# Fox attention kernel: first weights issued ahead of memsets, values ahead of the gates, four score banks with scores three steps ahead

### What is the reference?

```python
def fox_conv_layer(h, w_in, f_bias, conv_w, w_out):
    proj = h @ w_in
    q, k, v, f_logit, u_b, u_c, u_x = jnp.split(proj, cuts, axis=-1)
    a_out = forgetting_attention(heads(q), heads(k), heads(v), f_logit + f_bias)
    b_out = short_gated_conv(u_b, u_c, u_x, conv_w)
    return jnp.concatenate([a_out, b_out], axis=-1) @ w_out

def forgetting_attention(q, k, v, f_logit):
    c = cumsum(log_sigmoid(f_logit), axis=1)
    s = q @ k.T * scale + c[t] - c[s]            # causal
    return softmax(s) @ v

for layer in range(DEPTH):
    h = rms_norm(x, norm_mix[layer])
    x = x + (fox_conv_layer if layer % 2 == 0 else hgrn2_layer)(h, ...)
    x = x + swiglu(rms_norm(x, norm_ffn[layer]), ...)
return rms_norm(x, final_norm)
```

### What does the change do?

Five edits. The ring opens with one transfer only, which waits for x's rows 1 and not 3 of the first tile and is asked for in front of the fox layer's memsets; the rest of the ring is pumped behind them, and the memsets of the value buffers go in front of those of the rows. In the first layer the two value products of tile 1 are issued in front of the gate projection. `pump` takes banks 5 and 6 in turn. Scores take banks 0, 1, 2 and 7. Scores are issued three steps ahead.

```diff
             def _pump(self):
-                while self.i_issue < len(self.plan):
+                while self.i_issue < (len(self.plan) if self.open else 1):
...
-                          reads=[x_res[(3, 7, 3, 7)[i]][(0, 1, 2, 3)[i]]] if i < 4 else [], writes=res + [ring_sem_res[k]])
+                          reads=[x_res[(1, 7, 3, 7)[i]][(0, 1, 2, 3)[i]]] if i < 4 else [], writes=res + [ring_sem_res[k]])
...
-                b = 5 + nbank[0] % 3
+                b = 5 + nbank[0] % 2
...
-            for h in (0, 1):
-                fixed_rows(h)
-            for p in (0, 1):
-                fixed_ones(p)
             fq = qk_items(0)
             fv = v_items(0)
             wq0 = W.get(("ab_qk", gl, 0), ab_qk_d[ai, 0], NKC, 256)
+            for p in (0, 1):
+                fixed_ones(p)
+            for h in (0, 1):
+                fixed_rows(h)
+            if not W.open:
+                W.open = True
+                if not T.plan:
+                    W._pump()
...
                 if t == 2:
                     rd.need(3)
+                    if rd.ahead:
+                        v_mm(1, 0)
+                        v_mm(1, 1)
                     f_all()
                     f_scan()
+                    if rd.ahead:
+                        v_evac(1)
             W.release(wq0)
             late()
-            v_mm(1, 0)
-            f_split()
-            v_mm(1, 1)
-            v_mm(2, 0)
+            if rd.ahead:
+                v_mm(2, 0)
+                f_split()
+            else:
+                v_mm(1, 0)
+                f_split()
+                v_mm(1, 1)
+                v_mm(2, 0)
             v_mm(2, 1)
-            v_evac(1)
+            if not rd.ahead:
+                v_evac(1)
...
-            sbanks = [0, 1, 2]
+            sbanks = [0, 1, 2, 7]
...
-                sbk = sbanks[si % 3]
+                sbk = sbanks[si % 4]
...
-            emit_s(0)
-            emit_s(1)
+            for si in range(3):
+                emit_s(si)
...
-                if si + 2 < len(steps):
-                    emit_s(si + 2)
-                sbk = sbanks[si % 3]
+                if si + 3 < len(steps):
+                    emit_s(si + 3)
+                sbk = sbanks[si % 4]
```

More of the change, by code:

```diff
@@ L240, in __init__ @@
                 self.late = []
+                self.open = False
             def _place(self, nbytes):
```

### What did one profiled run look like?

One profiled execution on the slowest core, in us unless ns is written; L12 is line 12 of the kernel. 1 busy time (PEld: TensorE's weight loads), 2 busy tenths in 40 slices (PEclk: granted clock), 3 DMA queues, 4 the chain that ended last, 5 costly groups with the idle time before them and its releaser, 6 DMA issues.

```text
span 3444.5 us, 46312 instructions; the slowest of 8 cores (3440.7 to 3444.5 us)
## 1 busy us (share of the span) xinstructions
PE 3257.6 (95%) x16889; PEld 1581.6 (46%) x17210; DVE 1390.4 (40%) x2009; ACT 1202.7 (35%) x1790; POOL 291.7 (8%) x385
## 2 busy tenths in 40 slices
PE   6999999999999889999999898999999998999998
PEld 3444444444455434444445443444445554444443
DVE  4344431112667761111463445111145778511116
ACT  4666511001466641101246664110125665311013
POOL 2000000000022200000020000000001332000000
PEclk9999999999999999999999999999999999999999
DMA  5111032122022113122110110312211221131212
GB/s 140 20 20 25 14 64 48 26 44 40 16 35 36 30 26 62 35 38 44 26 22 8 32 31 14 65 32 45 37 22 28 41 35 32 25 65 30 46 25 98
DMA packets 42685, 131.09 MB, mean 38 GB/s; under 512 B 4416, under 2 KB 5120, under 8 KB 42464
## 3 DMA queue, kind: packets, MB, share of 16 engines
q0 software_dynamic: 33264, 110.67, 19.0%
q1 hardware_dynamic: 9200, 17.44, 1.6%
HBM read 230.17 MB, written 8.59 MB: 69 GB/s over the span
## 4 chain that ended last, share of the span: by engine, by line
PE 85%; DVE 5%; issue 4%; ACT 4%; DMA 1%; POOL 1%; DVEq 0%; ACTq 0%; another core or an unknown queue 0%; SPq 0%; POOLq 0%
PE ps L318 33%; PE ps L620 11%; PE ps L328 9%; PE ps L1075 7%; PE ps L513 6%; PE ps L483 5%; PE ps L1008 3%; PE ps L942 3%; PE ps L795 2%; PE ps L1124 2%; DVE xT_sb L488 1%; DVE hT_sb L420 1%; PE ps L863 1%; PE ps L360 1%; ACT U L990 1%
## 5 line engine op out<-in xcount | busy, mean ns | idle before, releaser
L318 PE MATMUL ps<-hT_sb,ring 128*128 128x512 bf16 x5144 | 1128.5, 379 | 12.3 <-ACT U L597 6.7
L318 PEld LDWEIGHTS ps<-hT_sb,ring 128*128 128x128 bf16 x5248 | 513.2, 98 | 626.8 <-issue 8.5
L597 ACT ACTIVATE U<-ps 128x2048 bf16<-128x2048 f32 x88 | 165.2, 1877 | 1371.4 <-PE ps L318 1371.3
L600 DVE TENSOR_TENSOR U<-U,ps 128x2048 bf16<-128x2048 bf16 x84 | 192.2, 2288 | 947.3 <-PE ps L318 923.0
L620 PE MATMUL ps<-U,ring 128*128 128x512 bf16 x1756 | 385.2, 379 | 1.8
L1075 PE MATMUL ps<-hT_sb,ring 128*128 128x512 bf16 x1504 | 353.2, 381 | 30.3 <-DVE U L1105 16.5
L990 ACT ACTIVATE U<-ps 128x512 bf16<-128x512 f32 (+3 forms) x640 | 304.2, 536 | 196.4 <-PE ps L946 106.4
L328 PE MATMUL ps<-hT_sb,ring 128*128 128x512 bf16 x1496 | 350.2, 379 | 4.3 <-DMA ring<-ab_qk 1.5
L620 PEld LDWEIGHTS ps<-U,ring 128*128 128x128 bf16 x1792 | 175.3, 98 | 211.5
L1008 PE MATMUL ps<-U 128*128 128x512 bf16 (+3 forms) x616 | 210.2, 345 | 32.6 <-ACT U L990 31.7
L1075 PEld LDWEIGHTS ps<-hT_sb,ring 128*128 128x128 bf16 x1536 | 145.8, 98 | 198.8 <-issue 45.2
(11 more groups left out here) (135 smaller groups left out, 2876.3 us busy)
## 6 DMA issues: line engine op xcount, KB each, us to landing
ring<-ffn_in POOLq DMA_DIRECT2D x88, 512.0 KB, 5.1
ring<-ffn_out POOLq DMA_DIRECT2D x16, 896.0 KB, 7.9
U<-ffn_out POOLq DMA_DIRECT2D x16, 512.0 KB, 12.9
yT<-xT_sb SPq DMA_DIRECT2D x16, 512.0 KB, 3.4
ring<-c_v POOLq DMA_DIRECT2D x14, 512.0 KB, 5.1
xT_sb<-xT SPq DMA_DIRECT2D x6, 1024.0 KB, 21.0
ring<-ab_qk POOLq DMA_DIRECT2D x8, 512.0 KB, 5.6
ring<-ab_cx POOLq DMA_DIRECT2D x8, 512.0 KB, 6.5
```

What stands on the lines that cost most here:

```text
L318: inst = nc.tensor.matmul(ps[0:m, banks[tt], :], lhsT=w.ap[:, kc, c0:c0 + m], rhs=hT[:, kc, tt * 512:(tt + 1) * 512], start=(kc == 0), sto ...
L600: T.op(DVE, lambda: nc.vector.tensor_tensor(out=v4(ubuf(jj, 1).ap), in0=v4(st.ap), in1=ps[:, 4:8, :], op=ALU.mult), reads=flat_res(st, ban ...
```

### What were the times without the change?

| | |
|---|---|
| time, median of 3 runs | 3446.34 us (3446.28 to 3446.47) |
| profiled execution: time / span of the slowest core | 3445.57 / 3444.5 us |
| TensorE busy | 3257.6 us, 95% |
| VectorE busy / ScalarE busy | 1390.4 us, 40% / 1202.7 us, 35% |
| GpSimd busy | 291.7 us, 8% |
| granted TensorE clock, all cores | 0.994 to 0.996 |

### What was predicted before the run?

TensorE, running in program order, was taken to set the end, so closed gaps count in full. 3446.3 - 3 - 3.7 - 4 + 6 = 3441.6 us; predicted 3441 us, range 3432 to 3448.

### What happened to the run time?

The edit hardly moved the run time (-0.18%).

The changed kernel takes 3440.38 us in the median against 3446.28 us, a ratio of 0.9982 (95% interval 0.9974 to 0.9990), 6 us less. Ratios here compare undisturbed executions, some executions of either kernel being longer by a slower clock on one die; where a time is worked out from a ratio, it is the ratio times 3446.3 us.

The account below looks back on a forecast made before the run.

Parts of the forecast that it names:

- the first weights: Opening, first projections: 5.71 us wait for the ring's first transfer goes if issued at about 11; 3 us kept.
- the values ahead of the gates: First layer only: two value products fill the gate projection's 3.75 us wait for the last normalised tile; 3.7 us gained.
- the scores: Both attention layers: a third score ahead shrinks only short waits for the exponential before attention products; 4 us gained in all.
- the two banks: Before first scores: third back-to-back projection waits for the first one's eviction; 3 us lost per attention layer, 6 in two.
- the opening: Start of the kernel: earlier first transfer gains 3 us, value products before the gate projection 3.7 us more.
- The forecast's faster side: Attention: the deeper score queue takes half of the 31.7 us of waits for the exponential, giving 3430 us.
- The contention: Opening: the earlier first transfer shares the DMA engines with x's second tile; 3 of 5.7 us kept.
- The feared stall all through attention: Attention: two banks also stall convolution evictions, 0.1 us for each of 160 products, 16 us, giving 3457 us.

### Why was the prediction right in its sum and wrong in its terms?

The forecast was 3441 us, from 3 us for the first weights, 3.7 us for the values ahead of the gates and 4 us for the scores, less 6 us for the two banks. Measured was 3440.4 us. That agreement is luck: the scores brought over three times their term, the opening brought nothing, the two banks cost more, and these errors offset each other.

**The main cause of the gain is the deeper score queue**, the third score ahead with the fourth bank that holds it; these two were not tried apart. With the two-bank edit alone the kernel is 8.6 us slower than before (ratio 1.0025); with the deeper score queue added to it, it is 6.2 us faster (0.9982). The difference, 14.8 us, is what the queue brings. The two intervals are 4 to 5 us each way, and the recorded starts of one execution each agree: with the queue the two attention layers take 302.0 and 304.0 us on the median core against 310.1 and 311.4 us, and the first matmul of the FFN behind layer 2 comes at 2144.3 against 2158.9 us. The forecast had 4 us. Its mechanism was right: the waits of about 1.1 us behind the normaliser of a finished query tile stay, 14 long gaps before and 13 after in layer 0, and only short ones go. The step that failed is "Only the short waits shrink: 4 us in all, with what hides in the matmul pitch". The short gaps were sized by the marked waits of the profile. A matmul drawn 0.38 us lets the next start after 0.22, so most of a short wait is not marked; by the starts, the gaps of 0.12 to 0.70 us came to 8.0 us in layer 0 on core 0 and fell to 0.9. The forecast's faster side, half of the 31.7 us of marked waits, is near 14.8 us in size but not in kind: the marked waits fell by 2.3 us.

**The opening was taken for what the code was meant to do, not for what it does.** The forecast counted 6.7 us gained. The opening edits alone gave a ratio of 1.0012 (0.9999 to 1.0024): no gain, and a first score 3.2 us later. The switch that should hold the weight ring at one transfer is thrown already in the planning pass, so the memsets come behind transfers that wait for x until 41.3 us, and the sums of tile 3 wait 8.5 to 9.3 us through ScalarE's evacuations. With the switch thrown in the building pass alone, the kernel took 3432 us (ratio 0.9958), 8 us less than the changed kernel. On the median core the projections in front of the first scores began at 75.7 us before, at 77.1 us in the changed kernel and at 69.8 us with the switch put right. So the opening is worth 6.0 us when the memsets run early, near the forecast's 6.7, and costs 1.4 us when they run late.

**First weights: 3 us kept of 5.7.** The step was "Of the 5.7 us I keep 3". On core 0 the wait of 5.8 us went; the wait for the second half of tile 1 grew from 1.3 to 4.3 us, and a new one of 2.5 us stands in front of the first values, whose transfer waits for that slice of x. By waits, 0.3 us is left of 5.8. By starts it is more: the projections of tile 1 begin 1.7 us sooner on the median core (40.7 against 42.4), in part since the first projections are drawn shorter, 4.57 against 5.05 us on core 0. Either way it is less than 3. The contention was foreseen, and counted once where it came twice. The Trainium skill, in "DMA: Bandwidth & Descriptors", section "Queues, rings and completion order", says that each DMA engine takes turns among the queues that have work; the trace agrees in so far as the sums of that slice of x started 2.5 us later on the median core (24.8 against 22.3) once the weights were under way beside it.

**Values ahead of the gates.** The 3.75 us gap closed to 0.25 us on core 0, as forecast. It brought more than the forecast's 3.7 us, since the gate projection behind the gap had run at a lower clock. Busy time of core 0 from 58 to 62 us, before and after (columns: length, busy of PE, PEld, DVE, ACT and POOL, granted clock, DMA share, GB/s):

```profile
58.00:62.00 4.00, 4.00 (x37) 1.61 (x30) 0.00 (x0) 0.81 (x2) 0.00 (x0) 0.68 0.00 0
58.00:62.00 4.00, 4.00 (x30) 2.82 (x29) 3.90 (x6) 2.25 (x4) 0.00 (x0) 1.00 0.00 0
```

The 32 matmuls of the gate projection were drawn 3.33 us long at the lower clock and are 1.91 us now, 1.4 us that the forecast had not counted.

**Two banks: 3 us in each attention layer.** Right in place, and too small: the two-bank edit alone cost 8.6 us, not 6. The wait was forecast at 4.3 us and is 4.2, and the attention behind it gives back 1.6 and 1.8 us in the two layers, where about 1 was forecast. The part that was not foreseen is the clock. TensorE stood 4.2 us, and then ran at a granted clock of 0.50, so that the first score came 5.8 us later in layer 0; the stretch up to that of layer 2 grew by 6.2 us. The feared stall all through attention did not come: with two banks the attention of layer 0 took 310.1 us against 311.7.

The parts do not add up exactly: -6.2 us for scores and banks and +4.1 us for the opening would give -2.1, and -6.2 was measured. The intervals are wide enough to hold that. Part of it is seen on the median core: the first score comes 6.1 us later with scores and banks alone, 3.2 us later with the opening alone, and 6.9 us later with both, so 2.4 us overlap. The opening edits make the second of the three projections wait 1.3 us for the eviction of values, with three banks too; the third then waits 2.7 us for its bank and not 4.2. On two of the eight cores the clock stays at 1.00 and the third projection takes 1.89 us; on the others it takes 2.3 to 3.4, against 3.57 with scores and banks alone.

### What carries over to other kernels?

Size short waits from the starts of instructions, not from the gaps between drawn bars: on a pipelined engine a wait shorter than the drawn tail is invisible, and many of them can be the largest term. A program that is built in two passes needs each state flag checked in both; the order in which GpSimd issues tells whether the code did what its diff says. A wait that TensorE stands can cost more than its length: here 4.2 us cost 5.8, since the work behind it ran at half the clock. When a queue of buffers is deepened at the cost of another, look for the place where the other is used back to back, and take away what its first user waits for, here the row memsets, which was not tried.

### What did the runs show of the hardware?

- A wait of 4.2 us on TensorE brought the granted clock from 1.00 to 0.50 (2.4 to 1.2 GHz), and 8 matmuls were drawn 3.57 us long and not 1.89; two waits of 1.3 and 2.7 us with a projection between them left it at 1.00 on core 0 of the changed kernel, while core 2 of the same kernel, with waits of 1.31 and 2.71 us, fell (0.74 in the mean of 84 to 88 us). The Trainium skill, in "TensorE: Matmul & The Clock Gate", section "Part 1: The HAM clock gate (the 'warmup' mystery)", says that an idle TensorE goes back to half its clock; the 0.50 here agrees, and the two cores show that the same waits can go either way.
- A 128x512 matmul is drawn 0.38 us long and the next starts 0.22 us after it at full clock, so a wait of up to 0.16 us shows no idle time.
- In the profiled executions the eight cores lay 3.8 us apart before (3440.7 to 3444.5) and 9.3 us apart after (3432.0 to 3441.3). In the other executions that were compared the spread was 2.8 to 10.3 us before and 3.7 to 7.6 after, so this is no effect of the change. The first score of layer 0 came at 85.5 us on core 0 and at 88.5 us on core 2 of the changed kernel.
